# Scaling a second token block ahead of the low parts of the first block, behind the FFN of a two-layer encoder

### What is the reference?

```python
f = (jax.nn.silu(h @ w_gate[i]) * (h @ w_up[i])) @ w_down[i]
r = r + rms_norm(f, g_ffn_post[i])
e = p[i] @ w_ple[i]
gate = jax.nn.sigmoid(rms_norm(r, g_ple_gate[i]) @ w_ple_gate[i])
r = r + rms_norm(e * gate, g_ple_post[i])
```

### Which lines change?

In VectorE's program behind the FFN, block 1's eight `scaled` instructions now stand ahead of block 0's eight `low` instructions, not behind them. The instructions themselves, their waits, and all other engines' programs are as before.

```diff
@@ -2766,8 +2766,8 @@
                     down(NF - 1, 2 * KD + j, last=True)
                     scaled(post[0], j, j + 1)
                 inverse(post[1])
+                scaled(post[1])
                 low(pre[0])
-                scaled(post[1])
                 low(pre[1], 0, 2)
                 inverse(post[2])
                 low(pre[1], 2)
```

### What did one profiled run look like?

The page is one execution under the profiler, slowest core; times in us unless marked ns, Lnnn a source line. Parts: engine busy times, 40 slices in busy tenths (PEclk is TensorE's granted clock), DMA queues, the critical chain, the costliest instruction groups (busy, mean ns, idle before and its releaser), DMA issues.

```text
span 3121.6 us, 55764 instructions
## 1 busy us (share of the span) xinstructions
PE 2950.4 (95%) x18498; PEld 2842.9 (91%) x18498; DVE 2043.2 (65%) x3917; ACT 1255.6 (40%) x2663; POOL 1631.1 (52%) x1243
## 2 busy tenths in 40 slices
PE   7999999998999999998989999999799999999887
PEld 7889999987999999998988888889799999999887
DVE  4657888465666666667674589955665666666775
ACT  4334777344222222224442177753522222232352
POOL 4223555566555554555454455545755555554553
PEclk9999999998999999998989999999899999999998
DMA  3497544220111111113102666621211111111311
GB/s 114 162 324 244 146 126 129 100 97 35 48 40 54 47 40 60 40 48 124 41 21 104 190 156 148 141 82 70 82 41 54 47 40 54 47 44 57 122 38 56
DMA packets 175613, 281.94 MB, mean 90 GB/s; under 512 B 95248, under 2 KB 121376, under 8 KB 175120
## 3 DMA queue, kind: packets, MB, share of 16 engines
q1 hardware_dynamic: 175504, 280.51, 28.4%
HBM read 206.39 MB, written 74.07 MB: 90 GB/s over the span
## 4 chain that ended last, share of the span: by engine, by line
PE 63%; issue 14%; POOL 12%; DVE 7%; ACT 3%; DMA 1%; POOLq 0%; SPq 0%; ACTq 0%; DVEq 0%
PE ps L1531 27%; PE ps L1181 11%; PE ps L1183 11%; PE ps L1182 11%; POOL probs L1006 8%; PE ps L1471 2%; DVE sublayer_out L2361 1%; DVE act_lo L2376 1%; PE ps L1202 1%; PE ps L1216 1%; POOL pre_sums L964 1%; DVE post_sums L2337 1%; DVE pre_sums L2337 1%; DMA kA_lo<-stage_lo 1%; POOL weight_hi L928 1%
## 5 line engine op out<-in xcount | busy, mean ns | idle before, releaser
L2606 DVE TENSOR_TENSOR sublayer_out<-ps,sublayer_out 128x352 f32<-128x352 f32 x1008 | 527.4, 524 | 482.6 <-PE ps L1183 479.6
L1181 PE MATMUL ps<-act_hi,weight_hi 128*128 128x352 f32 (+2 forms) x1392 | 473.0, 340 | 30.2 <-DVE weight_lo L2405 10.9
L1006 POOL TENSOR_TENSOR probs<-probs,row_inv 128x1024 f32<-128x1024 f32 (+8 forms) x288 | 312.3, 1094 | 292.2 <-DVE row_inv L2538 291.8
L1182 PE MATMUL ps<-act_lo,weight_hi 128*128 128x352 f32 (+2 forms) x1392 | 459.6, 330 | 0.0
L1183 PE MATMUL ps<-act_hi,weight_lo 128*128 128x352 f32 (+2 forms) x1392 | 459.5, 330 | 0.0
L1531 PE MATMUL ps<-act_hi,weight_hi 128*128 128x352 f32 x1280 | 413.5, 323 | 1.6 <-DVE seven_parts L2643 1.6
L1531 PE MATMUL ps<-act_hi,weight_lo 128*128 128x352 f32 x1280 | 413.9, 323 | 0.0
L1531 PE MATMUL ps<-act_lo,weight_hi 128*128 128x352 f32 x1280 | 413.0, 323 | 0.0
L942 POOL TENSOR_TENSOR weight_lo<-weight_raw,weight_hi 128x1024 fp32r<-128x1024 f32 x113 | 278.7, 2467 | 232.1 <-ACT weight_hi L1937 215.4
L1084 POOL TENSOR_TENSOR weight_lo<-weight_raw,weight_hi 128x512 fp32r<-128x512 f32 x160 | 205.3, 1294 | 239.2 <-ACT weight_hi L2016 239.2
L1181 PEld LDWEIGHTS ps<-act_hi,weight_hi 128*128 128x128 f32 (+2 forms) x1392 | 268.1, 193 | 38.6 <-issue 24.1
(11 more groups left out here) (217 smaller groups left out, 7632.6 us busy)
## 6 DMA issues: line engine op xcount, KB each, us to landing
weight_raw<-units SPq DMA_DIRECT2D x201, 512.0 KB, 3.4
k_hi<-kB_hi SPq DMA_DIRECT2D x32, 328.0 KB
qA_hi<-stage_hi SPq DMA_DIRECT2D x16, 528.0 KB, 3.5
qA_lo<-stage_lo SPq DMA_DIRECT2D x16, 528.0 KB, 4.5
q_hi<-qA_hi SPq DMA_DIRECT2D x16, 528.0 KB
q_lo<-qA_lo SPq DMA_DIRECT2D x16, 528.0 KB
residual_kept<-residual SPq DMA_DIRECT2D x6, 1408.0 KB, 6.9
residual<-residual_kept SPq DMA_DIRECT2D x6, 1408.0 KB, 10.3
```

What stands on the lines that cost most here:

```text
L1006: pool.tensor_tensor(p, p, rinv[0:M, k:k + 1].to_broadcast((M, KEYS[tile])), ALU.mult).then_inc(at_p, 1)
L1181: nc.tensor.matmul(out, ah, bh, start=first, stop=False)
L1182: nc.tensor.matmul(out, ah, bl, start=False, stop=False)
L2606: V.tensor_tensor(y[:, m, c], src, y[:, m, c], ALU.add).then_inc(f_acc, 1)
```

### What were the times without the change?

| | us |
|---|---|
| time, median of 3 runs | 3128.71 (3122.16 to 3130.5) |
| time of the profiled execution | 3123.41 |
| span of the profile | 3121.6 |
| TensorE busy | 2950.4 (95%) |
| VectorE busy | 2043.2 (65%) |
| ScalarE busy | 1255.6 (40%) |
| GpSimd busy | 1631.1 (52%) |

### What was predicted before the run?

Where the change acts, TensorE was taken to wait on the other engines in turn. One delay of about 1.6 us a layer, 3.2 us in all (0.1%), gave a forecast of 3132 us, range 3126 to 3138.

### Did it help?

New time over old: 1.0025, so close to no change.

| | before | with the change |
|---|---|---|
| median | 3127.01 us (8 runs, 3120.34 to 3130.5) | 3134.31 us (8 runs, 3128.91 to 3136.94) |
| ratio to before | | 1.0025, 95% interval 1.0015 to 1.0036 |
| span of the profiled execution | 3121.6 us | 3134.9 us |

The change costs about 7.3 us, a small loss that is clear of zero. The two profiled executions differ by more than the medians do, and they reach the changed stage 3.5 us apart, with the same instructions ahead of it. So times inside the stage are counted here from one event that stands ahead of the move on VectorE: the start of block 1's diagonal (L2351). The stage ends with TensorE's column sums of block 0 for the next norm (the first L1202 on `pre_sums`).

The account below looks back on a forecast made before the run.

Parts of the forecast that it names:

- scaling block 1 sooner removes nothing: Behind the FFN: GpSimd's residual add, the rows' only reader, starts at 1469.46 behind block 2's sums; rows ready since 1467.1.
- VectorE would stand idle for the spread: VectorE, before block 1's scaling: idle until about 1461.2 us, because TensorE's spread is issued only at 1460.61.
- The eight low parts in their new place: VectorE, behind block 1's scaling: block 0's low parts run from 1465.2 to about 1472.7 us, ending 5.6 us later.
- TensorE's delay: First gate product: sixth low part near 1470.9, block 2's column sums about 1.4 us late; counted within 1.6 us a layer.
- VectorE's chain would be 1.6 us longer: Of 5.6 us, 4.0 were a wait for block 1's high parts; some 1.6 remain, moving block 2's scaling and residual add.
- The way to the other side: Low parts faster away from GpSimd, block 1 flows: regains 1.6 us and 1 more a layer, about 3126 us; faster 0.04.
- The way to the worse side: TensorE, starved longer, gets its lower clock for some us more in each layer: about 3139 us; chance of slower 0.10.

### Why was the prediction right, and where it was too small?

The forecast was 3132 us, within 0.3% of before but a little slower; measured were 3134.31 us, 0.25% slower. The direction was right, the size less than half: it counted a loss of 3.2 us and 7.3 us were measured. That the times lie only 2.3 us apart is in part luck, since the forecast started from 3128.71 us, and eight runs of the kernel before have a median of 3127.01 us.

**That scaling block 1 sooner removes nothing: right.** Its only reader, GpSimd's residual add, still starts directly behind the adds for block 2's sums (1473.21, where those end at 1473.26), although the scaled rows had been ready since 1468.90.

**That VectorE would stand idle for the spread: right in size.** The spread is the TensorE product that the scaling needs. VectorE waited 5.69 us for it and began the low parts 10.90 us behind block 1's diagonal; the forecast placed them at 10.75. But this wait alone is not the loss: with one operand of the low parts taken from PSUM (the values are then other ones), which left the wait in place (5.71 us), the kernel took 3128.11 us, 0.9998 of before.

**The eight low parts in their new place: mis-sized, and this is the step that failed.** They were put at 7.5 us, the length that they had in their old place. They took 9.50 us in layer 0 and 9.51 in layer 1, 1.19 us each. In the old place GpSimd was busy only until 1460.31 of the 1455.65 to 1463.18 us; in the new one it adds from the first low part to the last. The rows of the kernel before had shown this stretch: GpSimd's adds for block 2 and for block 1 fill 1464.25 to 1478.45 us there, and the forecast put the low parts at 1465.2 to 1472.7. A low part reads two tiles from SBUF, and so do GpSimd's adds. With one of the two operands in PSUM the eight took 4.02 us beside the same adds.

**TensorE's delay: too small, for two reasons.** It was put at 1.4 us for block 2's column sums and 1.6 us a layer. TensorE got its tiles 1.17 us apart, reached the sums 4.05 us late, and lost 4.1 us a layer, 8.2 in both. Of the 2.65 us between 1.4 and 4.05, some 1.6 are the later and slower low parts: the sixth was done about 18.0 us behind the diagonal, where 16.45 was forecast. The other 1.05 us is the sixth tile's own product behind its low part, which the forecast put at nothing; at the higher clock it takes 0.48 us.

**That VectorE's chain would be 1.6 us longer: also too small.** Block 2's scaling began 2.86 us later against the diagonal (28.17 us, before 25.31).

**The way to the other side pointed the wrong way.** It supposed that the low parts, freed of GpSimd, go faster in their new place. They met GpSimd for the whole time and went slower.

**The way to the worse side, TensorE at its lower clock for longer, came in part.** The granted clock over the stage was 0.86 and not 0.92. It accounts for about 0.6 us of the 4.05 us a layer; from the sums to the end of the stage TensorE took 30.07 us and 30.04 before, at a clock of 0.93 and 0.94.

The main cause, then: the move puts all of block 0's low parts into a stretch in which GpSimd works without a pause, so that TensorE's first gate product, begun 3.7 us later, is fed one tile per 1.17 us, and what it makes behind the sixth tile, block 2's column sums first, comes 4.05 us late. Two runs show that the late start and the slow pace are both needed: with the low parts made fast by an operand in PSUM, and as late as with the change, the time is 0.9998 of before (0.9989 to 1.0007); with four of the eight low parts put back ahead of the scaling it is 1.0002 (0.9992 to 1.0013). The direction of the collision isn't fixed. With the spread two products sooner, VectorE's low parts came first in layer 1 and ran at 0.51 us each, while GpSimd's five adds grew from 5.26 to 6.96 us; that layer lost 3.1 us all the same, 1.7 of them by late sums.

The Trainium skill, page "SBUF — State Buffer", section "Who interferes with whom", says that a VectorE instruction with two SBUF inputs contends with a GpSimd instruction that reads SBUF, and one with at most one SBUF input, outside the modes that use both ports, doesn't. The trace agrees: 1.19 us against 0.50 per low part beside GpSimd. The same section says that the order of issue decides which of the two blocks; that fits the exchanged loser in layer 1 of the run with the early spread.

Open: with the column sums made three tiles sooner, hardly later than before (15.65 us behind the diagonal against 15.11), only 1.5 us of the 4.1 came back in each layer by the edit, and 1.0011 of before remained (1.0000 to 1.0022). So the late end of the product costs more than the late sums do. Of the 1.5 us, 1.1 lie inside the product, about the time that the sums take on TensorE (1.09 us); what makes the other 0.4 us was not separated. Nor was it separated how much of what the two runs above gave back goes by way of TensorE's clock.

### What carries over to other kernels?

Before an instruction moves, look at what the other engines do in the stretch it moves into: its length in the old place holds only for the old neighbours. Where VectorE and GpSimd work side by side, note for each VectorE instruction how many of its tiles come from SBUF, and try to put those with a PSUM operand beside GpSimd's busy stretch and those with two SBUF operands into its pauses. And a result that is ready sooner is worth nothing while its only reader has something else to do first.

### What was unexpected in the hardware?

- The same VectorE instruction on the same tile took 0.51 us with GpSimd idle and 1.19 us beside GpSimd's adds, which themselves took 1.11 to 1.15 us each (5.54 us for five, 9.16 for eight): about one low part per GpSimd instruction. Mostly beside VectorE's scaling, eight of the same residual adds took 7.58 us, 0.95 each.
- The scaling, whose second tile lies in PSUM, didn't care: all 162 of its instructions in the kernel before took 564 to 583 ns, beside GpSimd's work or not.
- When VectorE was there first, it was GpSimd that stood back, and for more than one instruction: eight low parts ran through at 0.51 us each until 2985.56 us, and GpSimd's first add, begun at 2983.66, took 2.68 us; the four behind it took 0.93 us each.
- In the slowly fed stretch, after 3.49 us of standing still, TensorE's granted clock was 0.50 for 10 us. Yet between the first tile and the sums it set only the length of the sixth tile, which has no low part to wait for behind it.
